# Building the gate tables of a PEER layer from rounded one-hots and a rest: two matmuls for each token

## The chip, the cores and the metric

One core of a Trainium2 chip runs the whole program. The metric is the device time of one execution in microseconds. Engines are named as in the profile: PE (matmuls; PEld its weight loads), DVE (VectorE), ACT (ScalarE), POOL (GpSimd), SP (the queue that issues most transfers).

## What is computed

A transformer layer on 512 tokens of 1024 features: a mixing sub-layer (attention, recurrence, memory), then PEER, a retrieval over 128 x 128 one-neuron experts. The change is in the second:

```python
s = jnp.einsum('bthcd,hcnd->bthcn', qp, sub_keys)         # 8 heads, 2 x 128 keys
top_s, top_i = lax.top_k(s, 16)                           # 16 per half, then 16 of the 256 pairs
cand_i = top_i[..., 0, :, None] * 128 + top_i[..., 1, None, :]
gate = jax.nn.softmax(best_s, axis=-1)                    # 16 gates per head: 128 per token
a = jax.nn.gelu(jnp.einsum('nd,ned->ne', xt, u[it]))      # over the chosen experts
out = jnp.einsum('ne,ned->nd', a * gt, v[it])
```

The kernel serves half the tokens (256) by gathering their rows of v. For the other 256 it works densely over all experts, and so needs for each token a 128 x 128 table: the gate at (i, j) where expert 128 i + j was chosen, else zero.

## The kernel before

The program runs in stages, each a block in which every engine has its own list of instructions, ordered by hand, with semaphores between them. The change touches `build_gates` alone. There is no planner; an engine takes its list strictly in turn, so a waiting instruction holds up all that stand behind it.

The stage does two things side by side.

**u's activations.** 64 tiles of u are multiplied with the tokens. The number kind of u's operands (`F32R`, 4 bytes in memory) keeps fewer bits than a float, so each operand is split: ACT writes the rounded part (`split_ahead`, L1770), DVE the rest, u minus the rounded part (`rest_u`, L1708), and PE takes three products per part of the tile (`first_acts`, L196; 12 matmuls of 512 columns a tile). At step m ACT splits tile m + 3 (`AHEAD = 3`), and in its step m DVE makes the rest of tile m + 3, for which it waits for that split. After every fourth tile ACT applies Gelu twice (`gelu`, L1778).

**Gate tables.** Each of the 256 tokens has 128 chosen pairs, one per partition, with i, j and the gate in `chosen`. DVE writes, four tokens (a quad) at a time, `hot_j` (L1695, one instruction; a one at column j) and `hot_i` (L1699, four instructions; the gate at column i). PE multiplies them for each token (`products`, L1746); the sum over partitions is the token's table in PSUM. ACT copies the quad's tables into a chunk (`move`, L1785), which ACT's own queue stores in pieces (`store`, L1794). `hot_j`, `hot_i` and the PSUM tables have four slots each, so quad n waits for what quad n - 4 left.

64 quads go beside the first 48 tiles, in four chunks of 12 tiles and 16 quads: tile i of a chunk has one quad, every third tile two (`quads_of`). In a tile's turn each engine does:

- PE: the tile's activations, then the products of its quads;
- DVE: the one-hots of its quads, then the rest of the tile three ahead;
- ACT: the split of the tile three ahead, Gelu after every fourth, a store, then the moves of its quads.

The last 16 tiles have no quads. After the stage come the dense and gathered experts (`build_experts`), which read the stored tables.

Of the kernel before, what the change touches and what calls it, by code (L numbers as in the profile page):

```python
# [24 lines left out]
F32 = mybir.dt.float32  # L25
F32R = mybir.dt.float32r
U32 = mybir.dt.uint32
ALU = mybir.AluOpType
ACT = mybir.ActivationFunctionType
AX = mybir.AxisListType  # L30

P = 128
T, D, MEM = 512, 1024, 256
# [18 lines left out]
PH, NKEYS, TOPK = 8, 128, 16  # L52
NEG = -3.0e38
MASKED = -1.0e30
BANKS = 8
BANK = 512

# [2 lines left out]
USLOTS = 4  # L60
PRESPLIT, PREDONE = 4, 2
QEVERY = 3
GATHERED = 2 * P
DENSE = T - GATHERED
# [140 lines left out]
def build_mix(nc, dram, keep, psum):  # L205
# [16 lines left out]
    with ExitStack() as ctx:  # L222
# [71 lines left out]
        def bank(n):  # L294
            return psum[:, n % BANKS, :]

# [1296 lines left out]
def build_gates(nc, dram, keep, psum):  # L1593
# [7 lines left out]
    FOUR = 4  # L1601
    TILES = NKEYS - EARLY_ROUTING
    TURNS = TILES // USLOTS
    CHUNKS = DENSE // CHUNK
    QUADS = CHUNK // FOUR
    SPAN = 12
# [4 lines left out]
    with ExitStack() as ctx:  # L1611
        def sb(name, shape, dt=F32):
            return ctx.enter_context(nc.sbuf_tensor(name, shape, dt))

        def sem(name):
            return ctx.enter_context(nc.semaphore(name))

        chosen, gates, acts, h2hi, h2lo = keep["chosen"], keep["gates"], keep["acts"], keep["h2hi"], keep["h2lo"]
# [2 lines left out]
        keep["picked"] = nc.dram_tensor("picked", [P, 3, GATHERED], F32).ap()  # L1621
        keep["later"] = ExitStack()
        keep["u_again"] = [keep["later"].enter_context(nc.semaphore(f"u_again_in{i}")) for i in range(USLOTS)]
        hot_j = sb("hot_j", [P, USLOTS, FOUR, P])
        hot_i = sb("hot_i", [P, USLOTS, FOUR, P])
        chunk = sb("chunk", [P, 2, P, CHUNK])
        s_hot, s_prod, s_moved = sem("hot_r"), sem("gate_prod"), sem("gate_moved")
        s_st = keep["gates_out"]
# [2 lines left out]
        s_first, s_ast = keep["s_first"], keep["s_ast"]  # L1631
        DONE = EARLY_ROUTING // GROUP
        s_picked = sem("picked_out")
        block = ctx.enter_context(nc.Block())

        def u_hi_of(s):
# [5 lines left out]
        def quads_of(i):  # L1642

            first = i // 3 * 4 + i % 3
            return (first, first + 1) if i % 3 == 2 else (first,)

        def wait(eng, s, value):

            if not (isinstance(value, int) and value <= 0):
                eng.wait_ge(s, value)  # L1650
# [38 lines left out]
        @block.vector  # L1689
        def _(dve):  # L1690
            def one_hots(c, q):
                n, slot = c * QUADS + q, q % 4
                wait(dve, s_prod, n - 3)
                tokens = bass.ds(n * FOUR + GATHERED, FOUR)
                dve.tensor_tensor(hot_j[:, slot, :, :], iota[:].unsqueeze(1).to_broadcast([P, FOUR, P]),  # L1695
                                  chosen[:, 1, tokens].unsqueeze(2).to_broadcast([P, FOUR, P]), ALU.is_equal)
                for s in range(FOUR):
                    one = bass.ds(n * FOUR + GATHERED + s, 1)
                    last = dve.tensor_scalar(hot_i[:, slot, s, :], iota[:], chosen[:, 0, one], chosen[:, 2, one],  # L1699
                                             ALU.is_equal, ALU.mult)  # L1700
                last.then_inc(s_hot, 1)

            def rest_u(tile, e):
                m = tile + AHEAD
                s = (e + AHEAD) % USLOTS
                wait(dve, s_act, m - USLOTS + 1)
                dve.wait_ge(s_uhi, m - AHEAD + 1)
                dve.tensor_tensor(u_lo_of(s), u_raw[:, s, :, :], u_hi_of(s).bitcast(F32), ALU.subtract).then_inc(s_ulo, 1)  # L1708

            def beside(c):  # L1710
                for i in range(SPAN):
                    for q in quads_of(i):
                        one_hots(c, q)
                    rest_u(c * SPAN + i, i % USLOTS)

            beside(0)
            with dve.Fori(1, CHUNKS) as it:
                beside(it)
            with dve.Fori(BESIDE, TURNS - 1) as it:
                for e in range(USLOTS):  # L1720
                    rest_u(it * USLOTS + e, e)
            rest_u(TILES - USLOTS, 0)
            for e in range(2):

                dve.wait_ge(s_uhi, TILES - AHEAD + e + 1)
                dve.tensor_tensor(u_lo_of(e), u_raw[:, e, :, :], u_hi_of(e).bitcast(F32), ALU.subtract).then_inc(s_ulo, 1)

        @block.tensor
        def _(pe):
            def activations(group, within, s):  # L1730

                wait(pe, s_ulo, group * USLOTS + s - AHEAD + 1)
                for half in range(2):
                    if s == 0:
                        wait(pe, s_gel, group * 2 + half - 2)
                    last = first_acts(pe, psum, h2hi, h2lo, u_hi_of(s), u_lo_of(s), s, half, 2 * within + half)
                    if s == GROUP - 1 and half == 0:
                        last.then_inc(s_first, 1)
                last.then_inc(s_act, 1)

            def products(c, q):
                n, slot = c * QUADS + q, q % 4
                pe.wait_ge(s_hot, n + 1)
                wait(pe, s_moved, n - 3)
                for s in range(FOUR):
                    last = pe.matmul(psum[:, slot, s * P:(s + 1) * P], hot_j[:, slot, s, :], hot_i[:, slot, s, :],  # L1746
                                     start=True, stop=True)
                last.then_inc(s_prod, 1)

            def beside(c):  # L1750
                for i in range(SPAN):
                    activations(c * (SPAN // GROUP) + i // GROUP, i // GROUP, i % GROUP)
                    for q in quads_of(i):
                        products(c, q)

            beside(0)
            with pe.Fori(1, CHUNKS) as it:
                beside(it)
            for turn in range(BESIDE, TURNS):
                for e in range(USLOTS):  # L1760
                    activations(turn, turn % 3, e)

        @block.scalar
        def _(act):
            def split_ahead(turn, e):

                s, m = (e + AHEAD) % USLOTS, turn * USLOTS + e + AHEAD
                wait(act, s_u[s], (turn + (e + AHEAD) // USLOTS) * 16)
                wait(act, s_act, m - USLOTS + 1)
                act.copy(u_hi_of(s), u_raw[:, s, :, :]).then_inc(s_uhi, 1)  # L1770

            def gelu(turn, half):
                if half:
                    act.wait_ge(s_act, (turn + 1) * GROUP)
                else:
                    act.wait_ge(s_first, turn + DONE + 1)
                act.wait_ge(s_ast[half], (turn + DONE) * 16)
                act.activation(gel[:, half, :], psum[:, FIRST_BANKS[(2 * turn + half) % 3], :], ACT.Gelu).then_inc(s_gel, 1)  # L1778

            def move(c, q):  # L1780
                n, start = c * QUADS + q, q * FOUR
                if q == 0 and c >= 2:
                    act.wait_ge(s_st[c % 2], 16 * PIECES * (c // 2))
                act.wait_ge(s_prod, n + 1)
                act.copy(chunk[:, c % 2, :, start:start + FOUR],  # L1785
                         psum[:, q % 4, :].rearrange("p (s i) -> p i s", s=FOUR)).then_inc(s_moved, 1)

            def store(c, piece):

                if piece == 0:  # L1790
                    act.wait_ge(s_moved, (c + 1) * QUADS)
                w = P // PIECES
                rows = slice(piece * w, (piece + 1) * w)
                act.dma_start(gates[c, :, rows, :].rearrange("j i t -> j (i t)"),  # L1794
                              chunk[:, c % 2, rows, :].rearrange("p i t -> p (i t)")).then_inc(s_st[c % 2], 16)

            for m in range(TILES):
                turn, e = divmod(m, USLOTS)
                c, i = divmod(m, SPAN)
                if turn < TURNS - 1 or e == 0:  # L1800
                    split_ahead(turn, e)
                if e == GROUP - 1:
                    for half in range(2):
                        gelu(turn, half)
                if turn == TURNS - 1 and e in (1, 2):

                    act.wait_ge(keep["u_again"][e - 1], 16)
                    act.wait_ge(s_act, TILES - USLOTS + e)
                    act.copy(u_hi_of(e - 1), u_raw[:, e - 1, :, :]).then_inc(s_uhi, 1)
                if 1 <= c <= CHUNKS and i < PIECES:  # L1810
                    store(c - 1, i)
                if c < CHUNKS:
                    for q in quads_of(i):
                        move(c, q)
# [425 lines left out]
def _window_masks():  # L2240

    out = np.full((P, NT, 3, P), MASKED, np.float32)
    q = np.arange(P)
# [95 lines left out]
```

## Time and profile before

| | |
|---|---|
| median of 3 runs | 1751.03 us (1749.56 to 1751.22) |
| the profiled execution | 1750.45 us, of which the span from first to last instruction is 1748.6 us |
| mean granted TensorE clock | 0.987 |
| PE busy | 1687.6 us (97%) |
| DVE busy | 1134.6 us (65%) |
| ACT busy | 763.3 us (44%) |
| POOL busy | 856.1 us (49%) |

Matmuls are pipelined, so their durations overlap: what a matmul costs PE is the distance from its start to the next start, and a busy PE is not PE at its peak. The same holds in part for ACT and DVE, where an instruction starts some 0.09 us before its predecessor's record ends. Idle time of an engine is followed by the name of what it waited for. A line number is that of the kernel before.

### The profile page before, as it was taken

What the parts mean: (1) busy time and instruction counts of PE and PEld (TensorE: products, weight loads), DVE (VectorE), ACT (ScalarE), POOL (GpSimd) and SP (SyncE); (2) the same over time, 40 slices, a digit from 0 to 9 for tenths busy, and PEclk for the clock granted to TensorE, in tenths of its full rate; (3) what the DMA queues carried; (4) which work ended last, traced back from release to release, by engine and by line L of the source; (5) the groups of instructions that cost most, each with busy time, mean ns of one, the idle gap of its engine ahead of it and who ended that gap; (6) DMA issues with size and microseconds to landing.
All of it is one profiled execution on the core that took longest, in us unless ns stands there. A gap on an engine that the chain in (4) does not pass through costs nothing. (4 is left out here: it accounts for less than half of the span.)

```text
span 1748.6 us, 27200 instructions
## 1 busy us (share of the span) xinstructions
PE 1687.6 (97%) x8912; PEld 1286.9 (74%) x8912; DVE 1134.6 (65%) x2443; ACT 763.3 (44%) x1194; POOL 856.1 (49%) x711
## 2 busy tenths in 40 slices
PE   6989889989999999999989999999999999999997
PEld 5866645467777878888877777777777777777774
DVE  2676755427888887888546665665665665665665
ACT  5344445543333354555444444444443444344343
POOL 2363340036887880000037665665566666566663
PEclk9999989999999999999999999999999999999998
DMA  5321160065454465777879999999999999999996
GB/s 184 115 77 49 49 193 1 1 218 173 141 183 143 145 200 170 268 258 246 286 268 343 345 355 328 339 357 329 335 354 332 336 358 331 333 356 330 335 355 244
DMA packets 210553, 426.72 MB, mean 244 GB/s; under 512 B 23216, under 2 KB 123696, under 8 KB 210352
## 3 DMA queue, kind: packets, MB, share of 16 engines
q1 hardware_dynamic: 159520, 272.87, 46.2%
q0 software_dynamic: 45056, 134.38, 20.2%
q10 hardware_dynamic: 5904, 18.56, 2.9%
q8 instruction: 38, 0.62, 0.1%
q14 instruction: 35, 0.29, 0.1%
HBM read 389.69 MB, written 36.04 MB: 243 GB/s over the span
## 5 line engine op out<-in xcount | busy, mean ns | idle before, releaser
L2173 PE MATMUL psum<-h2hi,u_hi 128*128 128x512 f32 x1016 | 365.5, 398 | 0.0
L1990 POOL DMA_INDIRECT rows<-in_peer_v,row_i x248 | 243.8, 983 | 216.0 <-PE psum L2207 150.1
L1969 POOL DMA_INDIRECT spot<-acts_first,spot_i x256 | 275.9, 1078 | 84.4 <-issue 78.9
L2174 PE MATMUL psum<-h2hi,u_lo 128*128 128x256 f32 x1024 | 286.9, 280 | 0.0
L2173 PEld LDWEIGHTS psum<-h2hi,u_hi 128*128 128x128 f32 x1016 | 190.8, 188 | 69.6 <-issue 24.3
L2018 ACT ACTIVATE gel<-pre 128x256 f32<-128x256 f32 x128 | 53.4, 417 | 404.3 <-DVE pre L2063 404.3
L2185 PE MATMUL psum<-v_hi,w_hi 128*128 128x512 f32 x512 | 202.6, 396 | 2.4 <-DVE w_lo L2076 2.4
L2053 DVE TENSOR_TENSOR u_lo<-u_raw,u_hi 128x1024 fp32r<-128x1024 f32 x126 | 154.5, 1226 | 76.8 <-ACT u_hi L2008 76.2
L2185 PE MATMUL psum<-v_hi,w_lo 128*128 128x512 f32 x512 | 202.6, 396 | 0.0
L2185 PE MATMUL psum<-v_lo,w_hi 128*128 128x512 f32 x512 | 202.5, 395 | 0.0
L2174 PEld LDWEIGHTS psum<-h2hi,u_lo 128*128 128x128 f32 x1024 | 193.7, 189 | 4.4
L2058 DVE TENSOR_TENSOR v_lo<-v_raw,v_hi 128x1024 fp32r<-128x1024 f32 x128 | 156.0, 1218 | 3.0 <-ACT v_hi L2013 2.8
L2063 DVE TENSOR_REDUCE pre<-psum 128x256 f32<-128x512 f32 x128 | 88.5, 691 | 96.6 <-PE psum L2174 95.5
L1447 POOL TENSOR_TENSOR u_lo<-u_raw,u_hi 128x1024 fp32r<-128x1024 f32 x32 | 78.9, 2476 | 126.9 <-ACT u_hi L1391 126.9
L2013 ACT CAST v_hi<-v_raw 128x1024 fp32r<-128x1024 f32 x128 | 133.5, 1043 | 4.1 <-DMA v_raw<-in_peer_v 3.1
L2008 ACT CAST u_hi<-u_raw 128x1024 fp32r<-128x1024 f32 x126 | 131.5, 1044 | 0.0
L1958 POOL MEMSET coef<- 128x4096 f32 x1 | 3.5, 3515 | 244.5 <-POOLq L1611 244.5
L2185 PEld LDWEIGHTS psum<-v_hi,w_hi 128*128 128x128 f32 x512 | 96.1, 188 | 26.1 <-DVE w_lo L2076 2.9
L2185 PEld LDWEIGHTS psum<-v_hi,w_lo 128*128 128x128 f32 x512 | 96.2, 188 | 23.3
L2207 PE MATMUL psum<-rows,window 128*32 128x512 f32 x992 | 112.9, 595 | 0.0
L196 PE MATMUL psum<-u_hi_early,h2hi 128*128 128x512 f32 x264 | 108.2, 410 | 2.5 <-POOL u_lo_early L1447 2.0
L2185 PEld LDWEIGHTS psum<-v_lo,w_hi 128*128 128x128 f32 x512 | 96.2, 188 | 17.4
(266 smaller groups left out, 3453.7 us busy)
## 6 DMA issues: line engine op xcount, KB each, us to landing
u_raw<-in_peer_u SPq DMA_DIRECT2D x256, 512.0 KB, 5.2
v_raw<-in_peer_v SPq DMA_DIRECT2D x128, 512.0 KB, 7.2
acts_first<-gel SPq DMA_DIRECT2D x64, 256.0 KB, 2.5
gates<-chunk ACTq DMA_DIRECT2D x32, 512.0 KB, 5.6
g_in<-gates SPq DMA_DIRECT2D x64, 256.0 KB, 8.4
wring<-in_w_in SPq DMA_DIRECT2D x24, 512.0 KB, 3.3
wq_raw<-in_w_query SPq DMA_DIRECT2D x16, 512.0 KB, 5.1
w_out<-in_w_out SPq DMA_DIRECT2D x1, 4096.0 KB, 14.9
```

The lines of the kernel that those rows point to most:

```text
L196: last = pe.matmul(out, a[:, k, c], b[:, :, j], start=(k == 0 and i == 0), stop=(k == KD - 1 and i == 2))
L1969: pool.indirect_dma_start(spot[:, t:t + 1], None, spots, bass.IndirectOffsetOnAxis(ap=spot_i[:, t:t + 1], axis=0)).then_inc(s_spot, 16)
L1990: pool.indirect_dma_start(rows[:, slot, :], None, values, bass.IndirectOffsetOnAxis(ap=row_i[:, t:t + 1], axis=0)).then_inc(s_rows[q % PER ...
L2008: act.copy(u_hi[:, s % 2, :, :], u_raw[:, s, :, :]).then_inc(s_uhi, 1)
L2013: act.copy(v_hi[:, s % 2, :], v_raw[:, s, :]).then_inc(s_vhi, 1)
L2053: dve.tensor_tensor(u_lo[:, s % 2, :, :], u_raw[:, s, :, :], u_hi[:, s % 2, :, :].bitcast(F32), ALU.subtract).then_inc(s_ulo, 1)
L2058: dve.tensor_tensor(v_lo[:, s % 2, :], v_raw[:, s, :], v_hi[:, s % 2, :].bitcast(F32), ALU.subtract).then_inc(s_vlo, 1)
L2063: dve.tensor_reduce(pre[:, s % 2, :], psum[:, ACTS + s % 2, :].rearrange("p (a t) -> p t a", a=2), AX.X, ALU.add).then_inc(s_pre, 1)
L2173: pe.matmul(bank, u_hi[:, s % 2, k, :], h2hi[:, k, :], start=(k == 0), stop=False)
L2174: last = pe.matmul(bank[:, 0:DENSE], u_lo[:, s % 2, k, :], h2hi[:, k, GATHERED:T], start=False, stop=(k == KD - 1))
L2185: last = pe.matmul(psum[:, m, :], a[:, s % 2, t], b[:, s % 2, c], start=(kind == "first" and e == 0 and a is w_hi and b is v_hi), stop=(ki ...
L2207: last = pe.matmul(psum[j * COLS:(j + 1) * COLS, SUMS + half, :], window[:, z, j, :], row_of(kind, z, j)[:, c], start=(kind == "open" and ...
```

## The change

`hot_j` and `hot_i` become operands of u's kind. As that kind rounds the gate in `hot_i`, a second table `hot_low` holds what was lost. DVE first makes three rows for all 256 tokens: the rounded gates, the difference to the true ones, and the quotient `ratio` of that difference and the rounded gate. ACT then writes `hot_low = hot_i * ratio`, one instruction per token, a tile ahead of the products. PE adds both products in PSUM, and waits for `hot_low` where it waited for `hot_i`.

```diff
-        hot_j = sb("hot_j", [P, USLOTS, FOUR, P])
-        hot_i = sb("hot_i", [P, USLOTS, FOUR, P])
+        hot_j = sb("hot_j", [P, USLOTS, FOUR, P], F32R)
+        hot_i = sb("hot_i", [P, USLOTS, FOUR, P], F32R)
+        hot_low = sb("hot_low", [P, USLOTS, FOUR, P], F32R)
+        gate_hi = sb("gate_hi", [P, DENSE], F32R)
+        ratio = sb("gate_ratio", [P, DENSE])
+        bound = sb("gate_bound", [P, DENSE])
@@ build_gates, block.vector @@
+            gate = chosen[:, 2, GATHERED:T]
+            dve.tensor_scalar(gate_hi[:], gate, 1.0, None, ALU.mult).then_inc(s_table, 1)
+            dve.wait_ge(s_table, 1)
+            dve.tensor_scalar(bound[:], gate_hi[:].bitcast(F32), TINY, None, ALU.max).then_inc(s_table, 1)
+            dve.tensor_tensor(ratio[:], gate, gate_hi[:].bitcast(F32), ALU.subtract).then_inc(s_table, 1)
+            dve.wait_ge(s_table, 3)
+            dve.reciprocal(bound[:], bound[:]).then_inc(s_table, 1)
+            dve.wait_ge(s_table, 4)
+            dve.tensor_tensor(ratio[:], ratio[:], bound[:], ALU.mult).then_inc(s_table, 1)
@@ build_gates, block.tensor, products @@
-                pe.wait_ge(s_hot, n + 1)
+                pe.wait_ge(s_low, n + 1)
                 wait(pe, s_moved, n - 3)
                 for s in range(FOUR):
-                    last = pe.matmul(psum[:, slot, s * P:(s + 1) * P], hot_j[:, slot, s, :], hot_i[:, slot, s, :],
-                                     start=True, stop=True)
+                    out = psum[:, slot, s * P:(s + 1) * P]
+                    pe.matmul(out, hot_j[:, slot, s, :], hot_i[:, slot, s, :], start=True, stop=False)
+                    last = pe.matmul(out, hot_j[:, slot, s, :], hot_low[:, slot, s, :], start=False, stop=True)
@@ build_gates, block.scalar @@
+            def low_parts(c, q):
+                n, slot = c * QUADS + q, q % 4
+                act.wait_ge(s_hot, n + 1)
+                wait(act, s_prod, n - 3)
+                for s in range(FOUR):
+                    one = n * FOUR + s
+                    last = act.activation(hot_low[:, slot, s, :], hot_i[:, slot, s, :].bitcast(F32), ACT.Identity,
+                                          scale=ratio[:, one:one + 1])
+                last.then_inc(s_low, 1)
...
+            act.wait_ge(s_table, 5)
+            for q in quads_of(0):
+                low_parts(0, q)
             for m in range(TILES):
...
                 if 1 <= c <= CHUNKS and i < PIECES:
                     store(c - 1, i)
+                after, step = divmod(m + 1, SPAN)
+                if after < CHUNKS:
+                    for q in quads_of(step):
+                        low_parts(after, q)
                 if c < CHUNKS:
                     for q in quads_of(i):
                         move(c, q)
```

On ACT, the first steps of the stage before (each CAST is a split, each COPY a move; in brackets the semaphores waited for: `gate_prod` counts finished product quads, `part4_pe` finished tiles, `u4_in` landed tiles):

```order
L1770 CAST u_hi_early<-u_raw 128x1024
L1785 COPY chunk<-psum 128x128x4 [waits gate_prod]
L1770 CAST u_hi<-u_raw 128x1024 [waits part4_pe,u4_in0]
L1785 COPY chunk<-psum 128x128x4 [waits gate_prod]
L1770 CAST u_hi<-u_raw 128x1024 [waits part4_pe,u4_in1]
L1785 COPY chunk<-psum 128x128x4 [waits gate_prod] x2
```

The same steps now (`hot_r` counts DVE's finished quads of one-hots):

```order
L1810 ACTIVATE hot_low<-hot_i,gate_ratio 128x128 [waits hot_r,gate_ratio_r]
L1810 ACTIVATE hot_low<-hot_i,gate_ratio 128x128 x3
L1786 CAST u_hi_early<-u_raw 128x1024
L1810 ACTIVATE hot_low<-hot_i,gate_ratio 128x128 [waits hot_r]
L1810 ACTIVATE hot_low<-hot_i,gate_ratio 128x128 x3
L1801 COPY chunk<-psum 128x128x4 [waits gate_prod]
L1786 CAST u_hi<-u_raw 128x1024 [waits part4_pe,u4_in0]
L1810 ACTIVATE hot_low<-hot_i,gate_ratio 128x128 [waits hot_r]
L1810 ACTIVATE hot_low<-hot_i,gate_ratio 128x128 x3
L1810 ACTIVATE hot_low<-hot_i,gate_ratio 128x128 [waits hot_r]
L1810 ACTIVATE hot_low<-hot_i,gate_ratio 128x128 x3
L1801 COPY chunk<-psum 128x128x4 [waits gate_prod]
```

Between a step's split and its moves now stand the low parts of the next tile, which wait for DVE. On DVE, after the change, the first steps of the stage (`u4_hi_r` counts ACT's splits):

```order
L1723 TENSOR_SCALAR gate_hi<-chosen 128x256
L1725 TENSOR_SCALAR gate_bound<-gate_hi 128x256 [waits gate_ratio_r]
L1726 TENSOR_TENSOR gate_ratio<-chosen,gate_hi 128x256
L1728 RECIPROCAL gate_bound<-gate_bound 128x256 [waits gate_ratio_r]
L1730 TENSOR_TENSOR gate_ratio<-gate_ratio,gate_bound 128x256 [waits gate_ratio_r]
L1701 TENSOR_TENSOR hot_j<-iota,chosen 128x512
L1705 TENSOR_SCALAR hot_i<-iota,chosen 128x128 x4
L1714 TENSOR_TENSOR u_lo_early<-u_raw,u_hi_early 128x1024 [waits u4_hi_r]
L1701 TENSOR_TENSOR hot_j<-iota,chosen 128x512
L1705 TENSOR_SCALAR hot_i<-iota,chosen 128x128 x4
L1714 TENSOR_TENSOR u_lo<-u_raw,u_hi 128x1024 [waits u4_hi_r,part4_pe]
```

Five instructions stand ahead of the first one-hots; from there on DVE's order is that of before, each tile's one-hots behind the rest (`u_lo`) that the step before makes.

## Rows read from the trace of the kernel before

**Rows 1.** The page: busy time of engines.

```profile
PE 1687.6 (97%) x8912; PEld 1286.9 (74%) x8912; DVE 1134.6 (65%) x2443; ACT 763.3 (44%) x1194; POOL 856.1 (49%) x711
```

**Rows 2.** Busy us (count) of PE, PEld, DVE, ACT, POOL; clock; DMA: a stretch.

```profile
704.00:752.00 48.00, 48.00 (x274) 41.56 (x273) 40.44 (x93) 24.12 (x35) 0.00 (x0) 1.00 0.75 253
```

**Rows 3.** Timeline of PE in the gates stage (start, length in us).

```profile
651.56 0.77 PE L196 MATMUL psum<-u_hi,h2hi 128*128 128x512 f32 x1 [2.82 <-PEq L1287]
...
712.52 1.95 PE L1746 MATMUL psum<-hot_i,hot_j 128*128 128x128 f32 x16
...
714.77 0.40 PE L196 MATMUL psum<-u_lo_early,h2hi 128*128 128x512 f32 x1
715.00 0.39 PE L196 MATMUL psum<-u_hi_early,h2hi 128*128 128x512 f32 x1
...
844.23 1.95 PE L1746 MATMUL psum<-hot_i,hot_j 128*128 128x128 f32 x16
```

**Rows 4.** Timeline of ACT, one tile of the gates stage.

```profile
703.01 1.05 ACT L1770 CAST u_hi_early<-u_raw 128x1024 fp32r<-128x1024 f32 x1
...
706.22 0.59 ACT L1785 COPY chunk<-psum 128x512 f32<-128x512 f32 x1 [2.16 <-PE psum L1746]
...
706.71 1.05 ACT L1770 CAST u_hi<-u_raw 128x1024 fp32r<-128x1024 f32 x1
```

**Rows 5.** Timeline of DVE, the same tile.

```profile
704.10 1.23 DVE L1708 TENSOR_TENSOR u_lo_early<-u_raw,u_hi_early 128x1024 fp32r<-128x1024 f32 x1 [0.96 <-ACT u_hi_early L1770]
705.24 0.68 DVE L1695 TENSOR_TENSOR hot_j<-iota,chosen 128x512 f32<-128x512 f32 x1
705.84 1.11 DVE L1699 TENSOR_SCALAR hot_i<-iota,chosen 128x128 f32<-128x128 f32 x4
```

**Rows 6.** Waits, 656 to 848 us (total us, times, longest).

```profile
DVE u_lo L1708 <- ACT u_hi L1770: 18.4, 16, 3.9
DVE u_lo_early L1708 <- ACT u_hi_early L1770: 16.1, 16, 2.7
```

**Rows 7.** Groups by line, 656 to 848 us (busy us, mean ns | idle before).

```profile
L1746 PE MATMUL psum<-hot_i,hot_j 128*128 128x128 f32 x512 | 65.3, 276 | 0.0
...
L1785 ACT COPY chunk<-psum 128x512 f32<-128x512 f32 x64 | 37.6, 587 | 89.7 <-PE psum L1746 89.7
```

**Rows 8.** Timeline of weight loads behind a quad's products.

```profile
705.91 0.19 PEld L196 LDWEIGHTS psum<-u_hi,h2hi 128*128 128x128 f32 x1
706.02 0.19 PEld L196 LDWEIGHTS psum<-u_hi,h2lo 128*128 128x128 f32 x1
```

**Rows 9.** Groups by line and shape, DVE, whole span.

```profile
L2053 DVE TENSOR_TENSOR u_lo<-u_raw,u_hi 128x1024 fp32r<-128x1024 f32 x126 | 154.5, 1226 | 76.8 <-ACT u_hi L2008 76.2 <-PE psum L2174 0.6
...
L2070 DVE TENSOR_TENSOR wgt<-gel,g_in 128x256 f32<-128x256 f32 x128 | 54.8, 428 | 71.2 <-ACT gel L2018 71.2
L2076 DVE TENSOR_TENSOR w_lo<-wgt,w_hi 128x256 fp32r<-128x256 f32 x128 | 54.5, 426 | 60.5 <-ACT w_hi L2023 60.5
...
L666 DVE RECIPROCAL mT<-mT 128x512 f32<-128x512 f32 x2 | 6.7, 3350 | 2.0 <-ACT mT L472 2.0
...
L614 DVE TENSOR_SCALAR xn<-xn,rstd 128x1024 f32<-128x1024 f32 x3 | 2.1, 750 | 0.0
...
L1544 DVE RECIPROCAL ginv<-gsum 128x32 f32<-128x32 f32 x1 | 0.4, 353 | 0.0
```

**Rows 10.** Timeline of ACT in an earlier stage.

```profile
289.04 1.15 ACT L1038 ACTIVATE h2hi<-psum,gain_f 128x128 fp32r<-128x128 f32 x4
```

**Rows 11.** Groups by line and shape, ACT, whole span.

```profile
L498 ACT CAST w_hi<-wring 128x512 fp32r<-128x512 f32 x48 | 29.6, 627 | 59.4 <-PE psum L777 45.5 <-DMA wring<-in_w_in 12.8 <-issue 1.1
...
L1038 ACT ACTIVATE h2hi<-psum,gain_f 128x128 fp32r<-128x128 f32 x32 | 9.0, 375 | 5.6 <-PE psum L1246 5.6
```

**Rows 12.** Busy time by stretch (columns as rows 2), from the stage's first matmul.

```profile
651.60:657.60 6.00, 6.00 (x16) 4.84 (x17) 4.44 (x11) 0.98 (x1) 0.00 (x0) 0.50 0.79 250
657.60:664.00 6.40, 6.40 (x36) 5.44 (x35) 4.05 (x10) 3.07 (x4) 0.00 (x0) 0.99 0.70 218
```

More of the change, by code:

```diff
@@ L54 @@
 MASKED = -1.0e30
+TINY = 1.0e-37
 BANKS = 8
@@ L1633, in build_gates @@
         s_picked = sem("picked_out")
+        s_table, s_low = sem("gate_ratio_r"), sem("hot_low_r")
         block = ctx.enter_context(nc.Block())
```

## Prediction

> **What bounds the kernel now.** I read the page first, then the stage that the change touches, then one tile of it. Over the whole span PE is busy 97%, DVE 65% and ACT 44% [rows 1]: a change pays only where it takes time from PE, and it costs where it makes PE wait. The tables of busy time by stretch show the gates stage as PE's alone: PE 48.00 of 48 us, DVE 40.4, ACT 24.1 [rows 2]. The stage's first matmul starts at 651.56 and the last of the 512 product matmuls ends at 844.23 + 1.95 = 846.18, so the 48 tiles with products take 194.6 us; 4.05 us a tile [rows 3]. The next 16 tiles have none.
>
> Then one tile, engine by engine. ACT splits u from 703.01 to 704.06 and DVE takes the rest from 704.10, 0.04 us later, after idling 0.96 us for it; then hot_j at 705.24 and hot_i from 705.84 to 706.95 [rows 4, 5]. So DVE already lives on ACT's split: it waited 18.4 + 16.1 = 34.5 us for u_hi in this stretch [rows 6]. ACT, for its part, stands 89.7 us waiting for PE before its moves [rows 7]. All this is hidden, because DVE's rests run three tiles ahead of PE.
>
> **The change, part by part.** *Product matmuls.* Before, a token's one 4-byte product shows as two loads and two matmuls: 512 of each for 256 tokens [rows 7]. Sixteen take 1.95 us, the last 0.276 of it [rows 3, 7], so they start (1.95 - 0.276) / 15 = 0.112 us apart. After, there are two products a token, each with its own load: 512 pairs again. Weight loads of u's kind have starts 705.91 and 706.02, 0.11 apart [rows 8], while such a matmul of 512 columns needs 0.23 [rows 3] and one of 128 a quarter, 0.06. The load is thus the nearest price, 0.11, and I book no gain on PE; the bounds are 0.06 (a gain of 512 x 0.052 = 27 us of PE work) and 0.23, a 512-column matmul each (60 us more). The Trainium skill's page "TensorE: Matmul & The Clock Gate", section "Back-to-back issue gap", gives N / 2.4 + 2.5 ns, which is 56 ns at 128 columns and would halve the products; the loads 0.11 apart speak against it, and no row has a matmul of u's kind that narrow. The sum below is the same by either, since PE will be waiting.
>
> *Type of the one-hots.* DVE wrote 256 columns in 428 ns as plain floats and in 426 ns as u's kind [rows 9], so hot_j stays. No row has a TENSOR_SCALAR that writes u's kind. Below, nothing gets shorter; above, if it fell to the rate of TENSOR_TENSOR (1226 ns against 750 for 1024 columns [rows 9]), 128 columns would cost 0.06 more. I take no change, by the pair of 426 and 428.
>
> *The table.* Five DVE instructions over 256 gates stand ahead of the first one-hot. RECIPROCAL took 353 ns for 32 columns and 3350 for 512, so about 1.75 us for 256; the two TENSOR_TENSORs are 0.43 each and the two TENSOR_SCALARs no dearer [rows 9]. The five take some 3.4 us.
>
> *ACT's new work.* 256 ACTIVATEs with a per-partition scale. The same form read from PSUM ran four in 1.15 us [rows 10] at 375 ns each [rows 11]: (1.15 - 0.375) / 3 = 0.26 apart. Reading SBUF is dearer: 627 against 587 ns for 512 columns [rows 7, 11]. I take 0.28, or 1.12 a quad; bounds 0.25 and the full 0.375. The page "ScalarE: Activation LUTs" of the Trainium skill, section "What ACT_TABLE_LOAD costs", has 186 + 0.833 N ns, 93 more for a pointer operand and 93 of overlap: an estimate of 0.293 for 128 columns, which would add 47 x 4 x 0.013 = 2.4 us to the sum; no row shows this form from SBUF.
>
> By busy time alone this fits. Per 12 tiles ACT would have 12 splits of 1.05, 6 gelus and 16 moves of 0.49 (both of 512 PSUM columns) and 64 low parts of 0.28: 41.3 us [rows 4]. DVE has some 40 in 48 [rows 2], PE 12 x 4.05 = 48.6.
>
> *The new wait is what counts.* In step m ACT now does: split of tile m+3, low parts of tile m+1, move of tile m. The low parts wait for tile m+1's one-hots. On DVE those stand behind the rest of tile m+3, and that waits for the split ACT has just made. So ACT stands between its split and its low parts for DVE's whole tile, and the next split is queued behind them. The two engines, which used to run side by side, become one chain per tile:
> - split 1.05, crossing 0.04 [rows 4, 5];
> - DVE's rest, hot_j, hot_i to the end: 704.10 to 706.95 = 2.85 [rows 5];
> - crossing 0.04, low parts 1.12;
> together 5.10. Added to it are one move per quad, 706.22 to 706.71 = 0.49 [rows 4], and in each tile with two quads a second set of one-hots, 0.60 + 1.02 = 1.62 [rows 5]; its first low parts run beside that. The gelus (two every fourth step, 1 us) lie in ACT's 2.9 us of waiting. So do the stores that ACT's queue issues. SP loads u after DVE's rest, later than now but a tile of 6 us ahead of need; POOL has nothing here. hot_low's four slots wait for the product four quads back, long done.
>
> The sum, from the stage's start to the end of the last product: the table 3.4, first one-hots 1.7 and first low parts 1.2 = 6.3; 47 steps x 5.10 = 239.7; 16 second quads x 1.62 = 25.9; 62 moves x 0.49 = 30.4; the last two quads' matmuls 1.8. Together 304.1 against 194.6: **+109.5 us**. The 16 later tiles are PE's as before, and the stages after them see nothing. The profiled execution took 1750.45 us (span 1748.6, 1.85 around it), 0.6 below the median shown; 1750.45 + 109.5 = **1860 us**.
>
> PE would be idle for some 1.9 us in a one-quad tile (5.6 against 12 x 0.23 + 8 x 0.112 = 3.7). The granted clock can fall from 2.4 to 1.2 GHz for that: the stage's first matmul came after 2.82 us of idleness, and the clock stood at 0.50 in the 6 us that followed [rows 3, 12]. At half rate a one-quad tile takes twice 12 x 0.23 + 8 x 0.112, that is 7.3 us, 1.7 over the chain. But ACT needs a product only a whole step after its low parts, so lateness of 4 us is absorbed, and a PE that runs without gaps got its full clock back after those 6 us [rows 12]. I book nothing.
>
> **The rivals.** *No chain (the other side: faster).* If DVE had the one-hots of tile m+1 done before ACT reached their low parts, the low parts would not wait and ACT's 41 us would hide under PE's 48.6. The time is then 1752 with loads at 0.11 (the table's lead costs PE 1 to 2 us), and with matmuls of 0.06 some 27 us less, 1725. The Trainium skill's page "TensorE: Matmul & The Clock Gate" would put it there as well: 512 x 0.056 us less is 1723. The point that decides is which of the two, the one-hots of m+1 or the rest of m+3, stands first on DVE. For it speak the busy times; against it the order of DVE's rows, where the rest stands first, and the 34.5 us for which DVE waits on u_hi already. It takes a misreading of that order: 3 in 100.
>
> *Dearer instructions in the chain.* hot_i at 0.06 more: 63 quads x 4 x 0.06 = 15, so 1875. Low parts at 0.375: 47 x 4 x 0.095 = 18, so 1878. Both: 1893. For it speaks that no row shows either form exactly; against it the neighbours above. Either alone stays inside the range; beyond its end 5 in 100.
>
> *The clock stays low.* If PE were at half rate through the stage, the 48 tiles would take 2 x (48 x 12 x 0.23 + 64 x 8 x 0.112) = 380 us, 76 beyond the chain's 304: 1936; with the low level in half of the stage less than half of that, as lateness is absorbed. Against it speaks the recovery [rows 12]. 5 in 100.
>
> *It does not do what it says.* Two products for one would be no saving, since the one 4-byte product was already two loads and two matmuls; this is in my sum as zero and moves nothing while PE waits.
>
> **How the numbers follow.** The chain as summed has 87 in 100. The low bound of ACT's pace takes 6 us off, and crossings or drains that overlap more than I see perhaps 8 more, so 1846; at the top one of the two dearer forms, 1880. That leaves out the clock (5), both dear forms (5), no chain (3) and some of the main case (5). Runs of this kernel differ by 0.1%, so 0.2%, 3.5 us, is what a measurement can tell from no change. Faster 0.02 (the chainless case with cheap products), same 0.01 (chainless with loads at 0.11), slower 0.97.
>
> **What would show it.** Right: in the stage ACT waits for hot_i about 3 us in each step, DVE for u_hi about 2.8, and PE for hot_low 1.9 or more, some 100 us in all; the last product ends about 304 us after the stage's first matmul; 512 product matmuls still start about 0.11 apart where they follow each other; the stages behind have their old lengths. Wrong: PE without gaps in the stage, product matmuls 0.06 or over 0.2 apart, hot_i above 0.26 from start to start, or a granted clock at half through most of the stage.

## The result, and the profile of the changed kernel

The changed kernel took 1861.95 us (median of 6 runs, 1859.84 to 1864.49) against 1751.12 us before (median of 6, 1749.56 to 1753.63): 1.0632 times as long, 95% interval 1.0618 to 1.0645. The forecast was slower, 1860 us. PE, ACT and DVE below are TensorE, ScalarE and VectorE.

The page of the changed kernel, engines' busy time and the granted clock in 40 slices:

```profile
PE 1734.7 (93%) x8912; PEld 1310.5 (70%) x8912; DVE 1139.5 (61%) x2448; ACT 836.3 (45%) x1450; POOL 857.2 (46%) x711
...
PEclk9999999999999988888899999999999999999999
```

Next to [rows 1], the counts tell the change: 256 more instructions on ACT, 5 more on DVE, none on PE. The clock dips in slices of the gates stage alone.

The timeline of PE at the two ends of that stage (start, length in us; in brackets the idle time before and what ended it; line numbers are those of the kernel that is shown):

```profile
649.65 0.47 PE L197 MATMUL psum<-u_hi,h2hi 128*128 128x512 f32 x1 [2.95 <-PEq L1288]
...
655.90 0.33 PE L1762 MATMUL psum<-hot_i,hot_j 128*128 128x128 f32 x1 [2.03 <-ACT hot_low L1810]
...
954.25 0.27 PE L1763 MATMUL psum<-hot_low,hot_j 128*128 128x128 f32 x1
```

954.25 + 0.27 - 649.65 = 304.9 us, against 194.6 before [rows 3]: +110.3. The span grew by 112.2, from 1748.6 to 1860.8. The remaining 1.9 are small pieces: the stage began 1.9 us earlier, its 16 tiles without products took 1 us more (their first 7 us, from 954 on, ran at a mean clock of .76), and the stages behind 2.8 us more.

One stretch of 48 us in that stage, busy us and count of PE, PEld, DVE, ACT and POOL, then clock, DMA share and GB/s (for before see [rows 2]):

```profile
704.00:752.00 48.00, 38.33 (x175) 30.71 (x176) 24.57 (x57) 27.20 (x65) 0.00 (x0) 0.86 0.42 142
```

No engine is full. That is what a chain looks like: DVE and ACT take turns, and PE waits for what comes out. The waits of 650 to 960 us say who waits for whom (total us, times, longest):

```profile
ACT hot_low L1810 <- DVE hot_i L1705: 139.2, 64, 6.2
PEld psum L1762 <- ACT hot_low L1810: 71.7, 50, 2.8
DVE u_lo_early L1714 <- ACT u_hi_early L1786: 71.2, 25, 3.3
DVE u_lo L1714 <- ACT u_hi L1786: 70.5, 24, 3.3
PE psum L1762 <- ACT hot_low L1810: 62.5, 51, 2.2
```

ACT waits 139.2 us for DVE's one-hots, where before it had 89.7 us of slack behind PE [rows 7]; DVE waits 71.2 + 70.5 = 141.7 us for ACT's splits, 34.5 before [rows 6]. Two engines that each wait for the other are the signature to look for. One tile shows the ring: split, rest, one-hots, low parts, and back to the next split. ACT, then DVE:

```profile
707.01 1.04 ACT L1786 CAST u_hi_early<-u_raw 128x1024 fp32r<-128x1024 f32 x1
711.04 1.28 ACT L1810 ACTIVATE hot_low<-hot_i,gate_ratio 128x128 fp32r<-128x128 f32 x4 [2.99 <-DVE hot_i L1705]
712.23 1.04 ACT L1801 COPY chunk<-psum 128x512 f32<-128x512 f32 x2
713.17 1.05 ACT L1786 CAST u_hi<-u_raw 128x1024 fp32r<-128x1024 f32 x1
```

```profile
708.15 1.22 DVE L1714 TENSOR_TENSOR u_lo_early<-u_raw,u_hi_early 128x1024 fp32r<-128x1024 f32 x1 [2.83 <-ACT u_hi_early L1786]
709.30 0.69 DVE L1701 TENSOR_TENSOR hot_j<-iota,chosen 128x512 fp32r<-128x512 f32 x1
709.90 1.11 DVE L1705 TENSOR_SCALAR hot_i<-iota,chosen 128x128 fp32r<-128x128 f32 x4
```

The split ends at 708.05, DVE's rest starts at 708.15, the one-hots end at 711.01, the low parts start at 711.04; two moves follow, and only at 713.17, 6.16 us after the last one, comes the next split. Before, a tile took 4.05 us, and ACT's one wait in it was for PE [rows 4].

### The profile page after: what moved, and what is told of

Read it like the earlier page. It is cut to its first block and busy times, and to the rows that moved or that the text cites. A ratio compares the mean times of both kernels' runs of the same rounds, so it can differ in the third digit from the quotient of the medians.

```text
span 1860.8 us, 27522 instructions
## 1 busy us (share of the span) xinstructions
PE 1734.7 (93%) x8912; PEld 1310.5 (70%) x8912; DVE 1139.5 (61%) x2448; ACT 836.3 (45%) x1450; POOL 857.2 (46%) x711
## 5 line engine op out<-in xcount | busy, mean ns | idle before, releaser
L1810 ACT ACTIVATE hot_low<-hot_i,gate_ratio 128x128 fp32r<-128x128 f32 x256 | 81.8, 390 | 139.2 <-DVE hot_i L1705 139.2
L1762 PE MATMUL psum<-hot_i,hot_j 128*128 128x128 f32 x256 | 68.5, 302 | 63.1 <-ACT hot_low L1810 62.5
L197 PE MATMUL psum<-u_hi_early,h2hi 128*128 128x512 f32 x264 | 114.1, 432 | 2.6 <-POOL u_lo_early L1448 2.0
```

The lines of the kernel that those rows point to most:

```text
L197: last = pe.matmul(out, a[:, k, c], b[:, :, j], start=(k == 0 and i == 0), stop=(k == KD - 1 and i == 2))
```

## The experiments

Each kernel was timed against the kernel before on the same chip, where that one's median was 1749.72 to 1750.74 us; the ratios go by that, and a difference between two experiments carries a few us of noise.

**One-hots ahead of the rest.** The first question is whether the order makes the time or the added work does. DVE makes a tile's one-hots one step earlier; everything that the change added stays.

```
-            def beside(c):
+            def beside(c, last=False):
                 for i in range(SPAN):
-                    for q in quads_of(i):
-                        one_hots(c, q)
+                    after, step = divmod(i + 1, SPAN)
+                    if not (last and after):
+                        for q in quads_of(step):
+                            one_hots(c + after, q)
                     rest_u(c * SPAN + i, i % USLOTS)
...
+            for q in quads_of(0):
+                one_hots(0, q)
             beside(0)
...
```

> All work of the change stays; only VectorE's order changes: it makes a tile's one-hots before the rest of the u tile that it now makes after them, so the low parts of the next tile no longer wait for a rest that waits for the split ScalarE has just made. Theory (a serial ScalarE-VectorE-ScalarE chain per tile): the chain is gone, ScalarE's own work is 3 x 1.05 + 4 x 1.17 + 4 x .47 = 9.7 us in three tiles against TensorE's 12.15, so the stage is TensorE's again (194.6 us) plus 2 to 4 us for the table ahead of it: 1753 to 1757 us. Rival A (the added instructions themselves are dear: ScalarE's 256 low parts or the F32R kinds cost their time whatever the order): near 1862. Rival B (the clock, which falls again and again, takes the time): also near 1862 if it falls without the waits, near 1755 if the waits make it fall.

1753.02 us (10 runs), 1.0024 times before, interval 1.0012 to 1.0037. The stretch of 704 to 752 us in this kernel (columns as above):

```profile
704.00:752.00 48.00, 48.00 (x274) 41.53 (x274) 40.75 (x94) 42.28 (x100) 0.00 (x0) 1.00 0.76 253
```

PE is full again at full clock, with the 274 matmuls of [rows 2], and ACT carries 42.28 us beside it where it had 24.12. The waits of low parts for one-hots, and of PE for low parts, 650 to 1040 us:

```profile
ACT hot_low L1815 <- DVE hot_i L1705: 7.3, 5, 6.2
...
PE psum L1767 <- ACT hot_low L1815: 3.2, 1, 3.2
```

ACT's wait for one-hots fell from 139.2 to 7.3 us, 6.2 of it at the start, for the table and the first one-hots; PE waits once, 3.2 us, for the first low parts, near the 3.3 us by which the median exceeds the 1749.72 of the kernel before beside it (the interval is 2 to 6.5). So all that the change added costs some 3 us, and its order the rest. It also answers the clock: with the same products and no waits it stayed at 1.00 in this stretch.

**Move first.** A smaller step of the same kind, on ACT: it moves tile m's gates before it makes the low parts of tile m + 1.

```
+                if c < CHUNKS:
+                    for q in quads_of(i):
+                        move(c, q)
                 after, step = divmod(m + 1, SPAN)
                 if after < CHUNKS:
                     for q in quads_of(step):
                         low_parts(after, q)
-                if c < CHUNKS:
-                    for q in quads_of(i):
-                        move(c, q)
```

> ScalarE moves tile m's finished gates before it makes the low parts of tile m + 1, not after them; nothing else changes. Theory: the move (.465 us, some 63 of them, 29 us) leaves the serial chain, since it runs while VectorE makes the rest and the one-hots; the rest of the chain stays: 1862 - 29 = 1833 us. Rival A (ScalarE is the bound by its busy time): no change, 1862. Rival B (the order of the moves frees the chain altogether): 1755.

1833.56 us (1.0475 times before, 1.0456 to 1.0493): 28.4 us under the change, 29 expected. The moves that left the ring took their own length with them, no more. Waits of ACT and DVE, 640 to 930 us:

```profile
ACT hot_low L1810 <- DVE hot_i L1705: 69.2, 64, 6.2
DVE u_lo_early L1714 <- ACT u_hi_early L1786: 56.8, 25, 2.4
DVE u_lo L1714 <- ACT u_hi L1786: 55.2, 24, 2.4
...
ACT chunk L1801 <- PE psum L1763: 34.0, 39, 2.0
```

The 139.2 us of waiting for one-hots became 69.2: the moves (64 of about half a us) now lie in that gap, with 34.0 us of waiting for PE ahead of them.

**Low parts twice.** The opposite: more work in the ring, each low part made a first time into a second tile of the same shape that nothing reads.

```
+        spare = sb("hot_spare", [P, USLOTS, FOUR, P], F32R)
...
-                    last = act.activation(hot_low[:, slot, s, :], hot_i[:, slot, s, :].bitcast(F32), ACT.Identity,
-                                          scale=ratio[:, one:one + 1])
+                    for into in (spare, hot_low):
+                        last = act.activation(into[:, slot, s, :], hot_i[:, slot, s, :].bitcast(F32), ACT.Identity,
+                                              scale=ratio[:, one:one + 1])
```

> The changed kernel with each low part made twice, the first time into a tile that nothing reads: four activations more for each quad, 4 x .292 = 1.17 us. Theory: they stand in the serial chain in full, 63 quads x 1.17 = 74 us more, 1936 us. Rival (the stage has idle time on ScalarE, 139 us of waiting for the one-hots, that takes them up): 1862.

1931.98 us (1.1038, 1.1019 to 1.1057): 70.0 us more than the change, of 74 expected (the spans of the two profiled executions differ by 68.5). The missing part is an oversight in the expectation. In a tile with two quads the first quad's low parts run beside the second one-hots, 1.62 us; of 2.34 us of doubled low parts only 0.72 stick out there, so 16 x (1.17 - 0.72) = 7 us less, 67. The stretch of 704 to 752 us:

```profile
704.00:752.00 48.00, 36.38 (x136) 28.06 (x136) 20.39 (x46) 31.99 (x87) 0.00 (x0) 0.75 0.25 83
```

ACT was busy 31.99 us of 48, so here idle time on an engine did not take up work that stands in a ring.

**One-hots ahead, low parts twice.** Both edits together, to see where ACT's own work becomes the limit once the ring is open.

> The run with the one-hots ahead (1753) with each low part made twice. Now no chain, so only ScalarE's own work counts: in three tiles 3 x .95 + 4 x 2.34 + 4 x .465 + .75 x 1.1 = 14.9 us against TensorE's 12.15. Theory: ScalarE becomes the bound by 2.75 us in three tiles, 16 times, +44 us: 1797, to 1815 with its waits. Rival 1 (the chain's price comes back with any work added to ScalarE): 1753 + 74 = 1827 or more. Rival 2 (ScalarE has room for it): 1753.

1796.81 us (1.0264, 1.0247 to 1.0281), with ACT full in that stretch, and one wait for one-hots in the stage (650 to 900 us), at its start:

```profile
704.00:752.00 48.00, 42.67 (x221) 34.19 (x220) 33.19 (x76) 48.00 (x132) 0.00 (x0) 0.96 0.61 204
```

```profile
ACT hot_spare L1817 <- DVE hot_i L1706: 6.2, 1, 6.2
```

The same 256 activations cost 70 us in the ring and 44 outside it, where they cost only what exceeds PE's time.

**hot_i twice.** This separates the products and the type of the one-hots from the rest. Beside the part below, the tables and everything on ACT are taken out.

```
-                pe.wait_ge(s_low, n + 1)
+                pe.wait_ge(s_hot, n + 1)
...
-                    last = pe.matmul(out, hot_j[:, slot, s, :], hot_low[:, slot, s, :], start=False, stop=True)
+                    last = pe.matmul(out, hot_j[:, slot, s, :], hot_i[:, slot, s, :], start=False, stop=True)
```

> Leaves out the tables, the low parts and their waits: the two products of a token both take hot_i, in u's kind (the output then has each gate doubled and rounded). Everything that the change put on ScalarE and ahead of the stage is gone, while TensorE's 512 products in u's kind and VectorE's one-hots in u's kind stay. Theory: these cost what the four-byte product of before did, .11 us for each of 512, so 1751 us, within 2 us. Rival (the operands of u's kind are dear by themselves: VectorE's writing, TensorE's reading, or a clock that these products do not hold up): well over 1751, up to 1862.

1750.06 us, 1.0007 times before (0.9997 to 1.0017). So operands in u's kind cost nothing beyond that interval (0.5 us less to 3 us more), and two products in u's kind take what the one 4-byte product took.

**One product.** As above, with the second product of each token left out, and so the gate's rest.

```
-                    pe.matmul(out, hot_j[:, slot, s, :], hot_i[:, slot, s, :], start=True, stop=False)
-                    last = pe.matmul(out, hot_j[:, slot, s, :], hot_low[:, slot, s, :], start=False, stop=True)
+                    last = pe.matmul(out, hot_j[:, slot, s, :], hot_i[:, slot, s, :], start=True, stop=True)
```

> As the run with hot_i twice, with one product for each token in place of two (the gate's rest is left out, the gates are rounded to u's kind). Theory (a product in u's kind is held by its weight load, .11 us, and TensorE sets the tile's 4.05 us): 256 products fewer are 28 us less, 1723 us, if VectorE (3 x 1.14 + 4 x 1.63 = 9.9 us in three tiles against TensorE's 10.4) keeps out of the way; with VectorE's crossings in the path up to 1735. Rival (the pair's pace is set elsewhere than on TensorE, or a single product with its own load is no shorter than the pair): 1751.

1723.68 us (0.9844, 0.9823 to 0.9865), 26 us less than before; 256 products fewer, each with its load, at 0.11 are 28, which lies in the interval (24 to 31). Its timeline of PE, a tile of two quads, has the products in 1.00 us that took 1.95 [rows 3]; under it the stretch of 704 to 752 us:

```profile
710.59 1.00 PE L1748 MATMUL psum<-hot_i,hot_j 128*128 128x128 f32 x8
```

```profile
704.00:752.00 48.00, 48.00 (x247) 40.29 (x246) 46.95 (x110) 26.72 (x38) 0.00 (x0) 1.00 0.89 308
```

PE still bounds the stage, with DVE at 46.95 of 48 close behind. This is the only version that beats both kernels, and not the same computation: the gates lose the part that u's kind cannot hold. With that part kept in a second product, 512 products stay, and by the run with hot_i twice they gain nothing on PE.

**Low parts late.** If the tie of a step's low parts to the same step's split is the cause, ACT's order alone should cure it: low parts of tile m in step m, the moves one tile later, DVE as in the change.

```
-            for q in quads_of(0):
-                low_parts(0, q)
...
+                if c < CHUNKS:
+                    for q in quads_of(i):
+                        low_parts(c, q)
+                done, step = divmod(m - 1, SPAN)
+                if 0 <= done < CHUNKS:
+                    for q in quads_of(step):
+                        move(done, q)
                 if 1 <= c <= CHUNKS and i < PIECES:
                     store(c - 1, i)
-                after, step = divmod(m + 1, SPAN)
-                if after < CHUNKS:
-                    for q in quads_of(step):
-                        low_parts(after, q)
-                if c < CHUNKS:
-                    for q in quads_of(i):
-                        move(c, q)
```

> VectorE's order is that of the change; only ScalarE's is altered: in the step of tile m it makes the low parts of tile m itself, and moves tile m - 1 after them. These low parts wait for one-hots that stand behind a rest whose split was made a whole step before. Theory (the loop is the tie of one step's low parts to the same step's split, and either side can undo it): TensorE's pace returns, with a little waiting, as a second quad's low part ends 1.05 + 2.34 = 3.4 us after the u tile before, against .9 + 2.8 = 3.7 us until TensorE wants it, and a gelu pair (1.1 us, every fourth tile) can push it past: 1753 to 1768. Rival (three crossings between the engines for each quad cost their time in any order): no better than the run with the move first, 1833.

1791.48 us (1.0237, 1.022 to 1.0254): neither. The ring was open, as ACT's waits for one-hots in the stage (650 to 885 us) fell from 139.2 us to 1.1, but 38 us of the 109 that lie between the run with the one-hots ahead and the change stayed:

```profile
ACT hot_low L1810 <- DVE hot_i L1705: 1.1, 2, 0.6
```

ACT's timeline at one fourth step, then PE's:

```profile
744.95 0.60 ACT L1794 ACTIVATE gel<-psum 128x512 f32<-128x512 f32 x1 [1.19 <-PE psum L197]
746.35 0.60 ACT L1794 ACTIVATE gel<-psum 128x512 f32<-128x512 f32 x1 [0.81 <-PE psum L197]
...
746.85 1.26 ACT L1810 ACTIVATE hot_low<-hot_i,gate_ratio 128x128 fp32r<-128x128 f32 x4
```

```profile
745.92 0.40 PE L197 MATMUL psum<-u_lo_early,h2hi 128*128 128x512 f32 x1
748.16 0.33 PE L1762 MATMUL psum<-hot_i,hot_j 128*128 128x128 f32 x1 [1.85 <-ACT hot_low L1810]
...
749.40 0.55 PE L197 MATMUL psum<-u_hi,h2lo 128*128 128x512 f32 x1
749.74 0.63 PE L197 MATMUL psum<-u_lo,h2hi 128*128 128x512 f32 x1
750.17 0.63 PE L197 MATMUL psum<-u_hi,h2hi 128*128 128x512 f32 x1
```

I had counted the gelus' work and not their wait. The second gelu waits until PE has done tile m's own u products; the low parts that PE needs next stand behind it. The matmuls after the wait take 0.63 and start 0.43 apart instead of 0.40 and 0.23: PE is at 1.2 GHz. PE's waits in the stage, and the stage as one stretch, in the kernel before and then in this one (PE's busy time alone, then clock, DMA share and GB/s):

```profile
PE psum L1762 <- ACT hot_low L1810: 23.9, 13, 1.8
```

```profile
651.50:846.20 194.70, 194.64 (x1089) 0.98 0.69 230
650.80:884.20 233.40, 209.18 (x1089) 0.94 0.58 196
```

The stage lost 233.4 - 194.6 = 39 us: 23.9 are waits, and PE's busy time grew by 14.5 for the same 1089 matmuls. Most of the growth is the clock: a mean of .94 is 12% of 233.4 us at half rate, an estimate of 14 us of stretched work, and the .98 before gives 4. This reading was then tried.

**Low parts late, gelus after them.** Against the run before, only the two gelus move.

```
-                if e == GROUP - 1:
-                    for half in range(2):
-                        gelu(turn, half)
...
                     for q in quads_of(i):
                         low_parts(c, q)
+                if e == GROUP - 1:
+                    for half in range(2):
+                        gelu(turn, half)
```

> The run with a tile's own low parts in its step gave 1791 us, above its 1753 to 1768. Its waits: TensorE waited 24 us for low parts in 13 stretches, and the granted clock was .94 over the stage, with 1.2 GHz behind each such stretch. There ScalarE's order is, every fourth tile, split, two gelus, low parts; the second gelu waits until TensorE has done tile m's own u products, so that tile's low parts start only then, with TensorE next in need of them. This run moves the two gelus behind the low parts of that step and changes nothing else. Theory (the gelus' wait, about 1.8 us of TensorE's time in each of 12 turns, and the half clock behind it made the 38 us): gone, 1753 to 1757. Rival (the second quads' low parts are late by themselves, or three crossings cost their time): 1780 or more.

1755.02 us (1.0026, 1.0014 to 1.0037), and PE's waits for low parts are down to the one at the start of the stage:

```profile
PE psum L1762 <- ACT hot_low L1810: 2.0, 1, 2.0
```

So either side can open the ring, DVE's order or ACT's, with all of the change's work in place.

## Why the prediction was right

*The mechanism* was the one named: split, rest, one-hots and low parts as one chain per tile. The sum was 304.1 us for the stage, the trace has 304.9. ACT waits 139.2 / 48 = 2.9 us a step (about 3 forecast), DVE 141.7 / 49 = 2.9 (2.8).

That the sum came within 1 us is in part luck, since its terms missed both ways. ACT's first split of the stage and the one 47 steps later:

```profile
655.76 1.03 ACT L1786 CAST u_hi_early<-u_raw 128x1024 fp32r<-128x1024 f32 x1
953.74 1.04 ACT L1786 CAST u_hi_early<-u_raw 128x1024 fp32r<-128x1024 f32 x1
```

Between them lie 298.0 us. Less 62 moves of 0.47 and 16 second quads of 1.62 that is 5.17 a step, not 5.10: 3.2 us more than forecast. The moves took 1.2 less, the start 655.76 - 649.65 = 6.1 in place of 6.3, and the end 954.52 - 953.74 = 0.8 in place of 1.8.

*The terms.* The changed kernel's groups by shape, 640 to 960 us (DVE) and 650 to 960 us (ACT); busy us, mean ns:

```profile
L1705 DVE TENSOR_SCALAR hot_i<-iota,chosen 128x128 fp32r<-128x128 f32 x256 | 71.1, 343 | 0.0
L1701 DVE TENSOR_TENSOR hot_j<-iota,chosen 128x512 fp32r<-128x512 f32 x64 | 43.8, 685 | 0.0
...
L1728 DVE RECIPROCAL gate_bound<-gate_bound 128x256 f32<-128x256 f32 x1 | 1.8, 1753 | 0.0
```

```profile
L1810 ACT ACTIVATE hot_low<-hot_i,gate_ratio 128x128 fp32r<-128x128 f32 x256 | 81.8, 390 | 139.2 <-DVE hot_i L1705 139.2
L1801 ACT COPY chunk<-psum 128x512 f32<-128x512 f32 x64 | 34.7, 567 | 0.0
```

- The one-hots kept their price: hot_j 0.69 and four hot_i 1.11 in the timeline, as in [rows 5]. The reciprocal took 1.75 us, as forecast.
- A low part took 0.39, and four of them 1.28: (1.28 - 0.39) / 3 = 0.30 apart, not 0.28. The Trainium skill's page "ScalarE: Activation LUTs", section "What ACT_TABLE_LOAD costs", had given an estimate of 0.293, and these rows agree with it better than with the value that I took. From the first low part to the move behind them it is 712.23 - 711.04 = 1.19 us a quad, not 1.12, and 47 x 0.07 is the 3 us of the longer steps.
- A move took less, 1.04 - 0.57 = 0.47 us from start to start, not 0.49, which is 62 x 0.02 = 1 us the other way.

*The products.* A quad's products in the changed kernel, PE's timeline, and two of their loads:

```profile
713.18 0.22 PE L1762 MATMUL psum<-hot_i,hot_j 128*128 128x128 f32 x1
713.24 0.28 PE L1763 MATMUL psum<-hot_low,hot_j 128*128 128x128 f32 x1
...
713.91 0.27 PE L1763 MATMUL psum<-hot_low,hot_j 128*128 128x128 f32 x1
```

```profile
713.29 0.19 PEld L1762 LDWEIGHTS psum<-hot_i,hot_j 128*128 128x128 f32 x1
713.40 0.19 PEld L1763 LDWEIGHTS psum<-hot_low,hot_j 128*128 128x128 f32 x1
```

The last shown starts six products after the second, so (713.91 - 713.24) / 6 = 0.11, the price taken, and the loads start 0.11 apart as well. Only from the first product to the second is it 0.06. The prediction misread the page from which it quoted 56 ns: on the Trainium skill's page "TensorE: Matmul & The Clock Gate", section "Back-to-back issue gap", that is the gap of a matmul by itself, and the section says that it counts too little for narrow matmuls that each have a load, where some 81 ns were measured. Here it is 0.11 us, and the measurement decides. What bears on it stands on the same page of the Trainium skill, in the section "LDWEIGHTS (loading the stationary operand)": a load takes its columns over 1.2 ns, 107 ns for 128. The products 0.11 apart agree with it.

*What missed.* "PE for hot_low 1.9 or more, some 100 us in all" came out as 62.5 us. The prediction let the clock fall and PE absorb that, but did not take it off the wait. The stage as one stretch, PE alone:

```profile
649.60:954.60 305.00, 241.81 (x1089) 0.87 0.44 146
```

PE is busy 241.8 us with the 1089 matmuls that took it 194.6 before: 47 us more, and 62.5 + 47 is the 110 by which the stage grew. Most of the 47 is the clock: a mean of .87 is 26% of 305 us at half rate, an estimate of 40 us of work stretched in place of waiting, against 4 before. Then, "the table's lead costs PE 1 to 2 us" without the chain: the first run has 3.2. And the stages behind did not quite have their old lengths: 2.8 us more, with the other runs of this study between 0.4 less and 3.0 more. It goes with where the clock fell in the first two stretches of 10 us behind the gates stage: .83 and 1.00 before and with the one-hots ahead, .83 and .83 with hot_i twice and in the last run (1.4 and 1.8 more), 1.00 and .66 in the changed kernel and with the move first (2.8 and 3.0 more). What sets that was not tried.

*The rivals.* "No chain" was priced at 1752 with loads at 0.11; with the chain taken out by one order or the other the kernel took 1753 and 1755. "It does not do what it says" holds as booked: with hot_i twice, two products for one moved nothing. Dearer instructions fell with the rows above (hot_i 343 ns as before, low parts 0.30 apart), not with the run that has the one-hots ahead, where PE hides ACT's and DVE's work. A clock that stays low fell with the stage's mean of .87, where half rate throughout would be .50, and with the 1.00 in the run with the one-hots ahead.

## What to carry to other kernels

Where work is put on an engine with idle time, follow one item through all queues and ask what stands ahead of each thing that it waits for. If engine A waits for engine B's product and B's queue has, ahead of it, something that waits for what A has just made, the two run as one, and an instruction in the ring costs its full length, but for what runs beside another part of it, although no engine is full. Look for two engines that wait long for each other, by like amounts as here (139.2 and 141.7 us) or not (69.2 and 112.0 with the move first). The cure that worked here is to put a whole step between what one engine hands over and what it needs back, on either engine; count the waits of whatever stands in between, not only its work.

## What I had not expected of the hardware

The half clock cost nothing that shows where another engine set the pace, and time where PE did. In the changed kernel the mean granted clock was .86 of full speed over 704 to 752 us, and the stage came out at the chain's sum. The four runs with the move first had mean clocks of .961, .974, .961 and .988 over the whole execution and took 1836.46, 1832.35, 1833.96 and 1833.15 us: 4 us apart at most, though .027 in the mean clock over 1834 us is some 99 us more at half rate. With the low parts late it was .94 in the stage, and of the 39 us lost there some 10 to 14 were work at 1.2 GHz behind waits of 1.8 us. Where PE sets the pace, a short wait can cost more than its length.
